# Narrow projection chunk into the down-projection slots (layers 3, 4); last transposes of the dense stages between the tiles of the piece before; gate function's table loaded at the stage's start

## The chip, the cores and the metric

The kernel runs on one core of a Trainium2 chip. The metric is the device time of one execution in microseconds (us). The engines are TensorE (PE in the rows, with PEld for its weight loads), VectorE (DVE), ScalarE (ACT), GpSimd (POOL) and SyncE (SP), whose queue issues most transfers.

## The reference

A stack of four layers over x of 256 tokens by 1024, all in fp32. Layers 1 and 2 mix tokens with four scans and end in a dense gated stage (layer 1) and eight experts (layer 2). Layers 3 and 4 are alike:

```python
for l in range(DEPTH):                       # layers 3 and 4
    h = rmsnorm_2(x, g_pre_mix[l])
    (c_q, c_kv, k_r, p_in, s_u, s_v, cv_b, cv_c, cv_x,
     gate_logits) = split_cols(h @ w_in[l])
    y_a = mla_branch(c_q, c_kv, k_r, ...) @ w_br_a[l]
    y_b = pool_branch(p_in, ...) @ w_br_b[l]
    y_c = sgu_branch(s_u, s_v, ...) @ w_br_c[l]
    y_d = conv_branch(cv_b, cv_c, cv_x, ...) @ w_br_d[l]
    merged = sum of sigmoid(gate) * y over the four branches
    x = x + rmsnorm_2(merged @ w_out[l], g_post_mix[l])
    h = rmsnorm_2(x, g_pre_ffn[l])
    f = (silu(h @ w_ffn_gate[l]) * (h @ w_ffn_up[l])) @ w_ffn_down[l]
    x = x + rmsnorm_2(f, g_post_ffn[l])
```

The first 416 columns of `w_in` (c_q, c_kv, k_r) are the narrow chunk. The dense stage of layer 1 has the same gated form.

## The kernel before

The 256 tokens are two tiles (T = 2, index `i`) of 128. Most products are made exact enough by splitting: a weight piece of 128x1024 is copied by ScalarE into `w_hi` (`high_to`, `high_parts`), the rest goes by a subtraction into `w_lo`, on VectorE (`low_parts`, `low_range`) or on GpSimd (projection and gate pieces of layers 3 and 4), and TensorE takes three matmuls for each product (`split_product`, lines 946 to 951). There are four places for pieces; a piece can be copied when TensorE has used the piece four before it (`place_used`). The narrow chunk is not split: it goes as plain fp32 (`first_proj`, line 1385).

Weights come in through two ring slots (`ring`, 2 MB each), taken in turn by a list of items written in the order of use; SyncE walks the list (line 740 on) and waits for each item until the item two before it, in the same slot, is done with. Dense stages and experts have a third slot (`third_gu`) and three slots for down weights (`down_w`), which share their memory with the mixers' tiles. In layers 3 and 4 the list begins: narrow chunk (CQ), chunk PI, the up weights (`up`, which wait for the normed x), chunk SV, chunk CC. SV goes into the slot of the narrow chunk and waits for its last matmul.

TensorE in `mixers2`: transposes of the normed x and narrow matmuls by tile (`tile_starts`), chunk PI, the pooling matmuls (lines 1500 to 1502, after PI's banks are evicted), chunk SV, transposes of the latents (line 1509 on), chunk CC, and so on. ScalarE in `mixers2` (line 1965 on) evicts the narrow banks, copies SV's first two pieces (`high_to(M + 6)`), evicts PI, copies two more, evicts the pooling bank. VectorE makes the norms of the latents. GpSimd makes the low halves of PI, loads gains and small weights (`sgu_w` among them, line 868), then makes the low halves of SV and CC.

A dense stage (`ffn`, on TensorE line 1221) runs over NF = 11 chunks of 256 hidden columns. Chunk c: transposes of the hidden rows of chunk c-1 (line 1232), four pieces of gate and up weights, then two pieces of down weights with the hidden rows of chunk c-1 as stationary operand. ScalarE copies the transposed rows (`fhT_hi`, line 1882) and VectorE makes their low part (`fhT_lo`); then ScalarE applies the gate function (line 1894) and VectorE forms the product (line 2830). A twelfth round (c = NF) has only transposes and the last two down pieces.

The functions that the change touches, and what calls them:

## Time and profile before

| | us |
|---|---|
| median of 3 runs | 2511.67 |
| lowest, highest | 2508.75, 2514.28 |
| the profiled execution's own time | 2509.98 |
| its span | 2508.2 |
| TensorE busy | 2395.4 |
| VectorE busy | 1702.3 |
| ScalarE busy | 1381.8 |
| GpSimd busy | 408.7 |

A row of a timeline begins with the start from the span's beginning and the duration, both in us; then engine, line, operation, output from inputs, shape, count. In square brackets stands the idle time of the engine before it and what ended it. A wait is put down to what came last. Layer 1's dense stage runs from about 312 to 498 us, layer 3's from about 1871 to 2062, layer 4's from about 2309 to 2500; layers 3 and 4 begin at about 1626 and 2069.

### The profile page before, as it was taken

How to read it: one execution, taken by the hardware profiler on the slowest of the kernel's cores; microseconds unless marked ns; L12 is line 12 of the kernel's file. 1: busy time of each engine (PE TensorE's matmuls, PEld its weight loads, DVE VectorE, ACT ScalarE, POOL GpSimd, SP SyncE). 2: the span in 40 equal slices, each digit the busy share in tenths (PEclk: the TensorE clock that was granted, in tenths of full speed). 3: DMA queues.
4: the chain of work that ended last, by engine and by line, in shares of the span. 5: the costliest groups of instructions: out<-in, count | busy, mean ns of one | idle time of the engine just before them, and what ended most of it. 6: DMA issues, size and time to landing. Idle time of an engine off the chain costs nothing.

```text
span 2508.2 us, 31980 instructions
## 1 busy us (share of the span) xinstructions
PE 2395.4 (96%) x11841; PEld 1957.7 (78%) x11841; DVE 1702.3 (68%) x2292; ACT 1381.8 (55%) x1747; POOL 408.7 (16%) x229
## 2 busy tenths in 40 slices
PE   7999999999998999999999999899989989999998
PEld 6986788798866788888888888777768877776886
DVE  4847655466585889889889899874465555356555
ACT  4544354445422788888878887645334444533443
POOL 2156000003540000000000000065500006560000
PEclk9999999999998999999999999999999999999999
DMA  7434475344335999999999999654475625447550
GB/s 228 169 118 163 162 246 186 101 143 152 135 135 185 305 325 363 342 338 367 338 336 368 336 354 350 244 166 143 151 245 183 201 78 166 143 152 242 177 201 34
DMA packets 381876, 549.91 MB, mean 219 GB/s; under 512 B 27268, under 2 KB 283640, under 8 KB 381640
## 3 DMA queue, kind: packets, MB, share of 16 engines
q1 hardware_dynamic: 377392, 535.82, 62.9%
q0 software_dynamic: 4096, 12.11, 1.8%
q8 instruction: 69, 1.13, 0.2%
q10 hardware_dynamic: 288, 0.59, 0.1%
q14 instruction: 31, 0.25, 0.0%
HBM read 547.43 MB, written 1.05 MB: 219 GB/s over the span
## 4 chain that ended last, share of the span: by engine, by line
PE 80%; DVE 12%; DMA 4%; ACT 2%; issue 2%; POOL 0%; SPq 0%; DVEq 0%; ACTq 0%
PE mb L949 14%; PE mb L951 13%; PE mb L950 13%; PE pb L949 8%; PE pb L951 8%; PE pb L950 8%; DMA ring<-in_w_in 3%; PE pb L1446 2%; DVE w_lo L2772 2%; PE mb L1314 1%; PE pb L1069 1%; PE pb L1391 1%; PE mb L1096 1%; DVE merged L2258 1%; ACT w_hi L1759 1%
## 5 line engine op out<-in xcount | busy, mean ns | idle before, releaser
L2772 DVE TENSOR_TENSOR w_lo<-ring,w_hi 128x1024 fp32r<-128x1024 f32 x444 | 534.7, 1222 | 218.7 <-ACT w_hi L1759 169.0
L794 POOL TENSOR_TENSOR w_lo<-ring,w_hi 128x1024 fp32r<-128x1024 f32 x152 | 370.0, 2462 | 1443.8 <-DVE xn L2602 809.8
L1759 ACT ACTIVATE w_hi<-ring 128x1024 fp32r<-128x1024 f32 x340 | 348.4, 1054 | 316.2 <-PE pb L951 113.5
L949 PE MATMUL mb<-w_hi,hT_hi 128*128 128x512 f32 x1232 | 493.8, 401 | 7.6 <-DVE w_lo L2772 7.0
L951 PE MATMUL mb<-w_lo,hT_hi 128*128 128x512 f32 x1232 | 482.3, 391 | 0.0
L949 PE MATMUL pb<-w_hi,hT_hi 128*128 128x512 f32 (+1 forms) x928 | 354.7, 382 | 11.2 <-DVE low_rows L2772 6.5
L2772 DVE TENSOR_TENSOR w_lo<-down_w,w_hi 128x1024 fp32r<-128x1024 f32 x242 | 293.7, 1223 | 86.9 <-ACT w_hi L1759 79.2
L951 PE MATMUL pb<-w_lo,hT_hi 128*128 128x512 f32 (+1 forms) x928 | 345.3, 372 | 0.0
L950 PE MATMUL pb<-w_hi,low_rows 128*128 128x512 f32 (+1 forms) x928 | 345.1, 372 | 0.0
L1915 ACT ACTIVATE w_hi<-ring 128x1024 fp32r<-128x1024 f32 x256 | 268.8, 1057 | 29.8 <-PE mb L951 24.5
L949 PEld LDWEIGHTS mb<-w_hi,hT_hi 128*128 128x128 f32 x1232 | 232.1, 188 | 58.5 <-DVE w_lo L2772 12.4
L950 PE MATMUL mb<-w_hi,xg_lo 128*128 128x512 f32 x704 | 275.2, 391 | 0.0
L951 PEld LDWEIGHTS mb<-w_lo,hT_hi 128*128 128x128 f32 x1232 | 231.9, 188 | 50.0
L949 PEld LDWEIGHTS pb<-w_hi,hT_hi 128*128 128x128 f32 x928 | 178.7, 193 | 45.3 <-DVE low_rows L2772 6.4
L1915 ACT ACTIVATE w_hi<-down_w 128x1024 fp32r<-128x1024 f32 x176 | 187.0, 1062 | 41.1 <-PE mb L951 36.9
L950 PE MATMUL mb<-w_hi,low_rows 128*128 128x512 f32 x528 | 206.3, 391 | 0.0
L951 PEld LDWEIGHTS pb<-w_lo,hT_hi 128*128 128x128 f32 x928 | 178.2, 192 | 30.4
L950 PEld LDWEIGHTS pb<-w_hi,low_rows 128*128 128x128 f32 x928 | 179.0, 193 | 28.6 <-issue 1.0
L2772 DVE TENSOR_TENSOR w_lo<-third_gu,w_hi 128x1024 fp32r<-128x1024 f32 x132 | 159.4, 1222 | 38.1 <-ACT w_hi L1759 30.6
L950 PEld LDWEIGHTS mb<-w_hi,xg_lo 128*128 128x128 f32 x704 | 133.0, 189 | 24.9
L949 PE MATMUL mb<-w_hi,fhT_hi 128*128 128x512 f32 x352 | 137.6, 391 | 0.0
L951 PE MATMUL mb<-w_lo,fhT_hi 128*128 128x512 f32 x352 | 137.3, 390 | 0.0
(490 smaller groups left out, 3604.6 us busy)
## 6 DMA issues: line engine op xcount, KB each, us to landing
ring<-in_moe_w SPq DMA_DIRECT2D x128, 1024.0 KB, 9.1
ring<-in_w_in SPq DMA_DIRECT2D x50, 2048.0 KB, 8.0
down_w<-in_moe_w SPq DMA_DIRECT2D x88, 1024.0 KB, 12.1
third_gu<-in_moe_w SPq DMA_DIRECT2D x48, 1024.0 KB, 10.9
down_w<-in_w_ffn_down SPq DMA_DIRECT2D x22, 1024.0 KB, 9.9
ring<-in_w_out SPq DMA_DIRECT2D x8, 2048.0 KB, 7.9
ring<-in_ffn_w SPq DMA_DIRECT2D x16, 1024.0 KB, 7.9
ring<-in_w_ffn_gate SPq DMA_DIRECT2D x16, 1024.0 KB, 5.4
```

Of the source, the lines that this page charges most:

```text
L794: nc.gpsimd.tensor_tensor(w_lo[:, m % NPIECE], source[m][0], w_hi[:, m % NPIECE].bitcast(F32), ALU.subtract).then_inc(pool_split, 1)
L949: mm(o, a_hi, hi, start=start, stop=False)
L950: mm(o, a_lo, hi, start=False, stop=False)
L951: return mm(o, a_hi, lo, start=False, stop=stop)
L1069: ins = mm(bank[:], yT[:, b % 2, kk, i * P:(i + 1) * P], w[:, kk, h * 512:(h + 1) * 512], start=kk == 0, stop=kk == 1)
L1096: ins = mm(banks[i][:, h * w:(h + 1) * w], probs[:, h, at:at + P], v(j, h), start=n == 0, stop=n == len(parts) - 1)
L1314: ins = mm(mb[2 + half][:, (k % 4) * P:(k % 4 + 1) * P], xn[:, i, k * P:(k + 1) * P], sel[:, i], start=i == 0, stop=i == T - 1)
L1391: ins = mm(bank[:, 0:n], hT[:, k, i * P:(i + 1) * P], wv[:, k], start=k == 0, stop=k == KD - 1)
L1446: ins = mm(bank[:], src[:, kk, i * P:(i + 1) * P], w[:, kk, h * 512:(h + 1) * 512], start=kk == 0, stop=kk == n_k - 1)
L1759: f(w_hi[:, m % NPIECE], src, ACT.Copy).then_inc(w_hi_ready, 1)
L1915: f(w_hi[:, n % NPIECE], expert_piece(c, q), ACT.Copy).then_inc(e_hi_ready, 1)
L2772: return tt(dst, src, hi.bitcast(F32), ALU.subtract)
```

## The change

In layers 3 and 4 the narrow chunk no longer takes a ring slot. It is loaded into the second and third down slots (`narrow_cq`), as an item of its own behind PI; in layer 4 it waits for the last split of layer 3's dense stage. SV is now the second ring item, and the up weights stand between SV and CC. All later items of the two layers take the other slot than before. `first_proj` waits for the new transfer, and GpSimd loads `sgu_w`, whose place shares memory with the narrow chunk, after the narrow matmuls.

In the three dense stages the two down pieces of the last chunk but one are taken tile by tile: the first tile's matmuls of both pieces, then the transposes of the last chunk's hidden rows, then the second tile's matmuls. The transposed rows are copied out by tile, with semaphores of their own for the first tile (`first_hi`, `first_lo`). At the beginning of the stage ScalarE applies the gate function to one column of a constant.

```diff
@@ -333,6 +333,7 @@
         fhT_hi = sb("fhT_hi", [P, 2, S], F32R)
         fhT_lo = sb("fhT_lo", [P, 2, S], F32R)
         xg_lo = sb("xg_lo", [P, KD, P], F32R)
+        narrow_cq = down_w[:].rearrange("p s n -> p (s n)")[:, DN_W:DN_W + KD * 416].rearrange("p (k n) -> p k n", k=KD)
         mrow_all = merged[:, 0, 0:2 * S].rearrange("p (k s) -> p k s", k=2)
         mrow = mrow_all[0:NH]
 
@@ -444,6 +445,7 @@
         stored = sem("stored")
         dve_step = sem("dve_step")
         squares, xn_ready = sem("squares"), sem("xn_ready")
+        cq_in, first_hi, first_lo = sem("cq_in"), sem("first_hi"), sem("first_lo")
         ffn_x, down_read, tile_norm, hT_turned, second_turned = (sem(s) for s in (
             "ffn_x", "down_read", "tile_norm", "hT_turned", "second_turned"))
         half_ready, half_turned, tile_down = sem("half_ready"), sem("half_turned"), sem("tile_down")
@@ -646,13 +648,11 @@
             L = 2 + l
             B = BK[L]
             w_in = a["w_in_2"][l]
-            for c, (lo, n, js) in enumerate(CHUNKS2):
-                if c:
-                    split_item(L, ("proj", c), w_in, lo)
-                    if c == 1:
-                        items.append(("up", l))
-                else:
-                    add_item((L, "proj", c), ring_slot(), [by_k(w_in, lo, n)], (filled, B.filled(("proj", c, len(js) - 1))))
+            split_item(L, ("proj", 1), w_in, CHUNKS2[1][0])
+            items.append(("cq", l))
+            split_item(L, ("proj", 2), w_in, CHUNKS2[2][0])
+            items.append(("up", l))
+            split_item(L, ("proj", 3), w_in, CHUNKS2[3][0])
 
             def gates2(b, *hs_):
                 for h in hs_:
@@ -762,6 +762,12 @@
                     for col, n in NARROW:
                         sp.dma_start(narrow_w[:, :, at:at + n], a["w_in"][L][:, col:col + n].rearrange("(k p) n -> p k n", p=P)).then_inc(narrow_in, 16)
                         at += n
+                    continue
+                if item[0] == "cq":
+                    l = item[1]
+                    if l:
+                        sp.wait_ge(*low_done(FFN[1] + ALL_PIECES - 1))
+                    sp.dma_start(narrow_cq, a["w_in_2"][l][:, CQ:CQ + 416].rearrange("(k p) n -> p k n", p=P)).then_inc(cq_in, 16)
                     continue
                 if item[0] == "up":
                     l = item[1]
@@ -864,7 +870,7 @@
                 for aa in range(2):
                     for b_ in range(2):
                         pool.dma_start(pool_w[64 * b_:64 * b_ + 64, aa, :], a["pool_w_2"][l, 2 * aa + b_]).then_inc(pool_in_sem, 16)
-                pool.wait_ge(second_turned, 2 * l + 2)
+                pool.wait_ge(filled, BK[L].filled(("proj", 0, 1)))
                 pool.dma_start(sgu_w, a["sgu_w_2"][l].rearrange("g i j -> i g j")).then_inc(sgu_in, 16)
                 low_parts(MIX[L] + 4, MIX[L] + 16)
                 load_gain(n + 1, a["g_post_mix_2"][l])
@@ -1224,16 +1230,22 @@
 
                 for c in range(NF + 1):
                     g = u * NF + c
-                    if c:
+                    def turn_chunk(n):
                         for i in range(T):
-                            pe.wait_ge(h_ready, T * g - T + i + 1)
+                            pe.wait_ge(h_ready, T * n - T + i + 1)
                         for kk in range(2):
                             for i in range(T):
                                 ins = turn(mb[2][:, kk * S + i * P:kk * S + (i + 1) * P], fh[:, i, kk * P:(kk + 1) * P], ident)
                         ins.then_inc(ht_mm, 1)
+
+                    if 0 < c < NF:
+                        turn_chunk(g)
                     if c == NF:
-                        pe.wait_ge(ht_ready, g)
                         for i in range(T):
+                            if i == 0:
+                                pe.wait_ge(first_lo, u + 1)
+                            else:
+                                pe.wait_ge(ht_ready, g)
                             it = slice(i * P, (i + 1) * P)
                             for kk in range(2):
                                 m = FFN[u] + pieces(NF) + kk
@@ -1248,7 +1260,7 @@
                                     ins.then_inc(tile_down, 1)
                         continue
                     for n, (pc, q) in enumerate(PIECE_LIST):
-                        if pc != c:
+                        if pc != c or (c == NF - 1 and q >= GU_PIECES):
                             continue
                         if u == 0 and c == 0 and q == 1:
                             turn_half(0, 1)
@@ -1273,6 +1285,21 @@
                                     ins = split_product(pb[2 * i + h][:], fhT_hi[:, kk, it], fhT_lo[:, kk, it], m,
                                                         slice(h * 512, (h + 1) * 512), c == 1 and kk == 0, False)
                         ins.then_inc(w_used, 1)
+                    if c == NF - 1:
+                        pe.wait_ge(ht_ready, g)
+                        for i in range(T):
+                            it = slice(i * P, (i + 1) * P)
+                            for kk in range(2):
+                                m = FFN[u] + pieces(c) + GU_PIECES + kk
+                                if i == 0:
+                                    pe.wait_ge(*low_done(m))
+                                for h in range(2):
+                                    ins = split_product(pb[2 * i + h][:], fhT_hi[:, kk, it], fhT_lo[:, kk, it], m,
+                                                        slice(h * 512, (h + 1) * 512), False, False)
+                                if i == T - 1:
+                                    ins.then_inc(w_used, 1)
+                            if i == 0:
+                                turn_chunk(g + 1)
 
             def logits(half):
 
@@ -1385,7 +1412,8 @@
             def first_proj(l, i, bank, ks):
 
                 lo, n, _ = CHUNKS2[0]
-                wv = weights((2 + l, "proj", 0))[:, 0:KD * n].rearrange("p (k n) -> p k n", k=KD)
+                wv = narrow_cq
+                pe.wait_ge(cq_in, 16 * (l + 1))
                 for k in ks:
                     pe.wait_ge(hT_turned, 4 * l + 2 * i + k // 4 + 1)
                     ins = mm(bank[:, 0:n], hT[:, k, i * P:(i + 1) * P], wv[:, k], start=k == 0, stop=k == KD - 1)
@@ -1874,12 +1902,23 @@
 
             def ffn(u):
                 F = FFN[u]
+                act.wait_ge(ident_in, 16)
+                f(small[:, 158:159], ident[:, 0:1], ACT.Silu)
                 for c in range(NF + 1):
                     g = u * NF + c
                     if c:
                         high_to(F + min(pieces(c) + 3, ALL_PIECES))
                         act.wait_ge(ht_mm, g)
-                        f(fhT_hi[:].rearrange("p k s -> p (k s)"), mb[2][:], ACT.Copy).then_inc(ht_hi, 1)
+                        if c == NF:
+                            for i in range(T):
+                                if i:
+                                    act.wait_ge(*place_used(F + pieces(NF) - 1))
+                                    act.wait_ge(first_lo, u + 1)
+                                it = slice(i * P, (i + 1) * P)
+                                f(fhT_hi[:, :, it], mb[2][:].rearrange("p (k s) -> p k s", k=2)[:, :, it],
+                                  ACT.Copy).then_inc(ht_hi if i else first_hi, 1)
+                        else:
+                            f(fhT_hi[:].rearrange("p k s -> p (k s)"), mb[2][:], ACT.Copy).then_inc(ht_hi, 1)
                     if c < NF:
                         high_to(F + pieces(c + 1) + 1)
                         if c == 0:
@@ -2818,8 +2857,18 @@
                     if c:
                         low_parts(u, at, min(pieces(c) + 3, ALL_PIECES))
                         at = min(pieces(c) + 3, ALL_PIECES)
-                        v.wait_ge(ht_hi, g)
-                        low(fhT_lo[:].rearrange("p k s -> p (k s)"), mb[2][:], fhT_hi[:].rearrange("p k s -> p (k s)")).then_inc(ht_ready, 1)
+                        if c == NF:
+                            for i in range(T):
+                                if i:
+                                    v.wait_ge(ht_hi, g)
+                                else:
+                                    v.wait_ge(first_hi, u + 1)
+                                it = slice(i * P, (i + 1) * P)
+                                low(fhT_lo[:, :, it], mb[2][:].rearrange("p (k s) -> p k s", k=2)[:, :, it],
+                                    fhT_hi[:, :, it]).then_inc(ht_ready if i else first_lo, 1)
+                        else:
+                            v.wait_ge(ht_hi, g)
+                            low(fhT_lo[:].rearrange("p k s -> p (k s)"), mb[2][:], fhT_hi[:].rearrange("p k s -> p (k s)")).then_inc(ht_ready, 1)
                     if c < NF:
                         low_parts(u, at, pieces(c + 1) + 1)
                         at = pieces(c + 1) + 1
```

## Rows read from the trace of the kernel before

**Rows 1.** page, part 1: busy time of the span, by engine (us, share, instructions)

```profile
PE 2395.4 (96%) x11841; PEld 1957.7 (78%) x11841; DVE 1702.3 (68%) x2292; ACT 1381.8 (55%) x1747; POOL 408.7 (16%) x229
```

**Rows 2.** waits of TensorE, whole span: us in total, times, longest

```profile
PE mb L1500 <- ACT u_ret L1696: 7.7, 2, 4.2
PE mb L1232 <- DVE u_z L2830: 4.6, 3, 1.5
PE pb L949 <- DVE fhT_lo L2772: 4.2, 3, 1.4
```

**Rows 3.** chain that ended last, layer 3's start: start us, us, what

```profile
1641.46 11.91 DMA ring<-in_w_in
```

**Rows 4.** timeline, tail of layer 3's dense stage: start, us, engine, line [idle before]

```profile
2048.73 0.39 PE L949 MATMUL pb<-w_hi,fhT_hi 128*128 128x512 f32 x1
2049.44 0.48 DVE L2830 SCALAR_TENSOR_TENSOR u_z<-mb,small,xs 128x256 f32<-128x256 f32 x1 [0.46 <-ACT xs L1894]
2050.39 1.23 DVE L2772 TENSOR_TENSOR w_lo<-down_w,w_hi 128x1024 fp32r<-128x1024 f32 x1 [0.47 <-ACT w_hi L1759]
...
2054.18 0.60 PE L1232 MATMUL mb<-cst,u_z 128*128 128x128 f32 x4
2056.18 0.50 PE L949 MATMUL pb<-w_hi,fhT_hi 128*128 128x512 f32 x1 [1.41 <-DVE fhT_lo L2772]
```

**Rows 5.** timeline, layer 1's dense stage, first chunk; one row of layer 3's

```profile
319.11 1.28 ACT L1894 ACT_TABLE_LOAD   x1 [3.22 <-PE mb L951]
320.00 0.39 PE L951 MATMUL mb<-w_lo,hT_hi 128*128 128x512 f32 x1
320.40 0.84 ACT L1894 ACTIVATE xs<-mb,small 128x256 f32<-128x256 f32 x2
321.93 0.63 PE L1232 MATMUL mb<-cst,u_z 128*128 128x128 f32 x4 [1.55 <-DVE u_z L2830]
322.32 0.47 PE L949 MATMUL mb<-w_hi,hT_hi 128*128 128x512 f32 x1
...
1876.54 1.06 ACT L1759 ACTIVATE w_hi<-ring 128x1024 fp32r<-128x1024 f32 x1 [2.22 <-PE mb L951]
```

**Rows 6.** timeline, layer 3: second projection chunk's end, third's start

```profile
1653.39 2.00 ACT L1759 ACTIVATE w_hi<-ring 128x1024 fp32r<-128x1024 f32 x2 [11.41 <-DMA ring<-in_w_in]
1655.30 1.07 ACT L1696 ACTIVATE u_ret<-pb 128x512 f32<-128x512 f32 x2
1656.51 0.40 PE L1500 MATMUL mb<-cst,u_ret 128*64 128x128 f32 x2 [4.19 <-ACT u_ret L1696]
...
1671.41 0.60 PE L1509 MATMUL mb<-cst,u_ret 128*128 128x128 f32 x4
```

**Rows 7.** timeline, layer 4: the same two places on TensorE

```profile
2098.77 0.43 PE L1500 MATMUL mb<-cst,u_ret 128*64 128x128 f32 x2 [3.48 <-ACT u_ret L1696]
...
2112.12 0.60 PE L1509 MATMUL mb<-cst,u_ret 128*128 128x128 f32 x4
```

**Rows 8.** windows, layer 3: us, five engines' busy (x), granted clock, DMA, GB/s

```profile
1658.00:1660.00 2.00, 2.00 (x15) 1.67 (x13) 1.97 (x3) 0.75 (x2) 2.00 (x2) 0.50 0.32 118
```

**Rows 9.** DMA issues and first narrow matmuls, layer 3, then layer 4

```profile
1610.60 1.01 SPq L781 DMA_DIRECT2D ring<-in_w_in  x2
ring<-in_w_in SPq DMA_DIRECT2D x1, 1664.0 KB, 6.8
1628.22 5.11 PE L1391 MATMUL pb<-ring,hT 128*128 128x416 f32 x12
...
2070.93 5.62 PE L1391 MATMUL pb<-ring,hT 128*128 128x416 f32 x12
```

**Rows 10.** timeline, layer 3: GpSimd (POOL), and one op of VectorE beside it

```profile
1646.37 0.81 POOL L868 DMA_DIRECT2D ch_in<-in_sgu_w  x1
1654.53 9.44 POOL L794 TENSOR_TENSOR w_lo<-ring,w_hi 128x1024 fp32r<-128x1024 f32 x4 [7.35 <-ACT w_hi L1759]
...
1664.33 2.26 DVE L2124 TENSOR_TENSOR small<-small 128x2 f32<-128x2 f32 x1
```


## The prediction

> **What bounds the kernel now.** I read four views in this order. The page comes first: TensorE is busy 96% of the span [rows 1], so an edit pays only where it closes a gap on TensorE or raises its clock. Next the waits of TensorE over the whole span: each gap with what ended it. Three lines of that view belong to code that the diff touches [rows 2]: the pooling matmuls of layers 3 and 4 wait for ScalarE's eviction into u_ret (7.7 us, twice), the transposes of the dense stages wait for VectorE's gate product (4.6 us over 3 first chunks), and the last down matmuls wait for the low part of the transposed rows (4.2 us over 3 tails). The rest of the waits (norms, the attention, the experts) is untouched. Third, the chain in order of time says why the first of these exists: in layer 3 a transfer of a projection chunk lies on the path, 11.91 us from its issue at 1641.46 [rows 3]; layer 4 has the same. Last, the timeline around each place gives the instructions to count with. The reader is to see that all three gaps are short waits at the seams of stages, and that the third chunk's transfer, not any engine, makes the largest.
>
> **Part 1, the narrow chunk out of the ring (layers 3, 4).** Before, the narrow chunk holds one of two ring slots, and the third chunk (SV) can be requested only when the narrow matmuls have ended: the issue stands at 1641.46 [rows 3]. ScalarE works in order and reaches the split of SV's first pieces before the eviction of the second chunk (PI). It idles 11.41 us for the transfer, splits two pieces in 2.00, and only then evicts PI's two banks in 1.07; TensorE, which was through with PI, waits 4.19 us [rows 6]. After, SV is requested beside PI and the narrow chunk some 30 us earlier, and ScalarE splits its first pieces as PI's places come free, while PI's matmuls run. Then the last PI bank is evicted right after its last matmul: half of 1.07, so 0.54, and I allow 0.2 for two signals. The gap becomes 0.73. Layer 3 gains 4.19 - 0.73 = 3.46; layer 4, with a gap of 3.48 [rows 7], gains 2.75.
>
> Layer 3 has a second term. After its gap the granted clock reads 0.50 of full speed, the 1.2 GHz level [rows 8]. From the first pooling matmul to the next transposes TensorE needs 1671.41 - 1656.51 = 14.90 us in layer 3 [rows 6] and 2112.12 - 2098.77 = 13.35 in layer 4 [rows 7], for the same instructions. TensorE had idled 4.19 us in the one and 3.48 in the other. With a gap of 0.73 I expect the faster value in both: 1.55 more. Bounds: 0 (the clock falls all the same) and 1.55; I take 1.55, since 0.73 lies far under the 3.48 that kept the clock. Part 1: 3.46 + 1.55 + 2.75 = 7.76.
>
> What it adds. The narrow transfer now stands second in SyncE's queue. In layer 3 both first transfers are issued at 1610.60 within 1.01 us and the narrow one, then first, landed 6.8 us after its issue [rows 9]. PI in front of it is 2048 KB against 1664, so at most 6.8 x 2048 / 1664 = 8.4 us by the same rate; one after the other that is 1610.6 + 8.4 + 6.8 = 1625.8. Its first matmul starts at 1628.22 [rows 9], so it has 2.4 us to spare, and costs nothing. In layer 4 the narrow transfer gets a new wait, for the last split of layer 3's dense stage. Queued behind it on SyncE are SV, the up weights and chunk 4; who waits for it is TensorE's narrow matmuls. That split ends at 2050.39 + 1.23 = 2051.62 [rows 4], the data land at about 2058.4, the first matmul is at 2070.93 [rows 9]: 12.5 us to spare. SV follows within 8.4 us (an estimate from the same rate) in both layers, at 1634 and 2067, ahead of PI's matmuls. On GpSimd's queue the spatial weights now wait for the narrow matmuls instead of the last transposes; behind that stand the low halves of SV and chunk 4. GpSimd comes to this transfer at 1646.37 [rows 10], nearly 5 us after the narrow matmuls ended [rows 3], so the wait is met already. All later ring chunks take the other slot, in the same order and with the same distance of two: nothing.
>
> GpSimd's splits of SV move forward too and now run beside VectorE's latent norms. In layer 3 an op on 128x2 elements takes 2.26 us beside GpSimd's four splits (9.44 us together) [rows 10], where one on 128x256 takes 0.48 without them [rows 4]. The Trainium skill (SBUF — State Buffer, "SBUF: two separate sides") has a rule that speaks against moving them: a VectorE op with two SBUF inputs and a GpSimd op that reads SBUF lock one another out for a whole instruction. The trace agrees with it in the 2.26 us. What it can cost is worked out as a rival below.
>
> **Part 2, the last transposes between the two tiles (3 dense stages).** Before, the transposes start at 2054.18, ScalarE and VectorE copy them out, and the first down matmul is at 2056.18: 2.00 us, of them 1.41 waiting [rows 4]. Where other work follows at once, transposes to next matmul take 322.32 - 321.93 = 0.39 [rows 5]. So the gap is worth 1.61 (1.41 at least). After, the second tile's 12 matmuls stand behind the transposes. In the old tail 24 such matmuls run from 2048.73 to 2054.18, so 12 take 2.73 us, more than the 2.00 that copying out and signals took for both tiles; now it is one tile's half. Covered. The transposes move forward to 2048.73 + 2.73 = 2051.46; the rows that they turn are written at 2049.44 + 0.48 = 2049.92 [rows 4]: 1.5 us to spare. The last weight piece is split at 2051.62, its matmuls come after 2054. The second tile's copy waits for the old matmuls (about 2054.6) and has the first tile's 2.73 us as cover; ScalarE's next-layer splits and the sums of squares are queued behind that copy, with no loss, since these also wait for the first tile. If that cover were gone, the old 1.61 would be back. Everything behind the tails starts from the two tiles' ends, which both move: 3 x 1.61 = 4.83.
>
> **Part 3, the table early (3 dense stages).** The load takes 1.28 us at 319.11 and both gate functions follow at 320.40. The last matmul of the second tile starts at 320.00 and ends at 320.39 [rows 5]; without the load the first function would have run while TensorE worked, and the second would start at about 320.43 (end plus signal) instead of 320.40 + 0.84 / 2 - 0.05 = 320.77 as the pair now overlaps. So only 0.35 is on the path, not 1.28: 3 x 0.35 = 1.05, bounds 0 and 3.84. The moved load and its one-column function delay a weight split by at most 1.5 us; in layer 3 ScalarE idles 2.22 there [rows 5], and that piece is used only after the transposes at 321.93. Without that cover it would cost up to 1.5. The Trainium skill (ScalarE: Activation LUTs, "What ACT_TABLE_LOAD costs") adds a drain of about 1.38 us to the load; by it the gain would be (0.35 + 1.38) x 3 = 5.2. The trace disagrees: the function starts 0.01 after the load ends [rows 5], so the sum stays.
>
> **Sum.** 7.76 + 4.83 + 1.05 = 13.64. The profiled execution took 2509.98 us (its span is 2508.2), so 2496.3. The median of the three runs is 1.69 above that execution; counted from the median, 2498.0, which is my prediction. A change under 0.2%, some 5 us, can't be told from none here.
>
> **Rivals.**
> A. The wait of part 1 returns as another. Place: the latent transposes of layer 3 or 4, which need VectorE's norms. By the lock above VectorE loses at most the time that GpSimd works, 9.44 us. TensorE gets to these transposes at 1671.41 - 5.01 = 1666.4. For: VectorE is stretched there now. Against: it was stretched there by the same four splits before, and TensorE waited nothing at 1671.41 [rows 6]; these splits start earlier now. If all of part 1 is lost, 5.88 stays: 2505.8.
> B. Layer 3 still falls to half clock, or a second small wait eats as much: 12.1 gained, 2499.6.
> C. Parts 2 and 3 don't do what they say: a second table load before the first gate function, and transposes that wait as before because the gate product comes over 1.5 us later than its row. 7.76 stays: 2503.9. With A as well, nothing stays: 2511.7.
> D. Slower: the narrow chunk lands late. Place: the first narrow matmul of layers 3 and 4. Price: one for one beyond 2.4 and 12.5 us. It decides the sign once both layers together lose over 13.6 us beyond what is spare, and shows as slower from 18.6: 2517. For: it is second in the queue, or behind a new wait. Against: layer 3 would need a landing of about 31 us after the issue if it had to lose it all, against 6.8 in the row.
>
> **Chances.** Forecast 0.62, A 0.12, B 0.10, C 0.05, A with C 0.05, D 0.06. The range 2493 to 2506 takes in A, B and C, and below the forecast the upper bound of the table (2.8 more) and 2 us of spread between runs. Faster by over 0.2%: forecast, B, C and most of A (its 5.88 is close to the bound), 0.85; within 0.2%: 0.09; slower: 0.06.
>
> **What would show it.** The wait of the pooling matmuls under 1 us in both layers, and layer 3's stretch to the next transposes near 13.35; ScalarE without a wait for SV; no wait for the low part in the three tails, with the transposes 2.7 us after the gate matmuls; three table loads beside the short function and none before the first gate function. Wrong would be: a wait at the narrow matmuls, a new VectorE wait at the latent transposes, or a half clock after PI.

## The result, and the profile after

| | before | changed |
|---|---|---|
| median, beside each other | 2512.95 us (4 executions) | 2489.38 us (2488.02 to 2493.76, 4 executions) |
| ratio | | 0.9918, interval 0.9899 to 0.9938 |
| profiled execution | 2509.98 us (span 2508.2) | 2488.17 us (span 2486.3) |
| granted TensorE clock, mean of that execution | 0.981 | 0.984 |

The change is faster, as forecast, but by 21 to 24 us where 13.6 were forecast: 2489.38 lies 3.6 us below the low end of my range.

Page, part 1, of the changed kernel, then two lines of TensorE's waits over its whole span (us in total, times, longest):

```profile
PE 2386.1 (96%) x11841; PEld 1950.4 (78%) x11841; DVE 1718.9 (69%) x2295; ACT 1383.9 (56%) x1753; POOL 410.7 (17%) x229
```
```profile
PE mb L1528 <- ACT u_ret L1724: 1.5, 2, 0.8
PE mb L1238 <- DVE u_z L2879: 3.5, 3, 1.2
```

The pooling's wait fell from 7.7 to 1.5 us, the transposes' wait for the gate product from 4.6 to 3.5, and the line for fhT_lo (4.2) is gone [rows 2]. That is 11.5 us of waits. TensorE's busy time fell by 9.3 us as well [rows 1], with the same 11841 matmuls, so these ran at a higher clock (0.984 against 0.981 in the mean). I had booked 1.55 us for that.

Timeline of the changed kernel around the pooling of layer 3 and, in the last two rows, of layer 4 (start, us, engine, line):

```profile
1636.86 1.06 ACT L1787 ACTIVATE w_hi<-ring 128x1024 fp32r<-128x1024 f32 x1 [2.31 <-PE pb L957]
1643.60 0.60 ACT L1724 ACTIVATE u_ret<-pb 128x512 f32<-128x512 f32 x1 [3.02 <-PE pb L957]
1644.96 0.60 ACT L1724 ACTIVATE u_ret<-pb 128x512 f32<-128x512 f32 x1 [0.76 <-PE pb L957]
1645.70 0.40 PE L1528 MATMUL mb<-cst,u_ret 128*64 128x128 f32 x2 [0.78 <-ACT u_ret L1724]
1659.03 0.60 PE L1537 MATMUL mb<-cst,u_ret 128*128 128x128 f32 x4
2075.97 0.43 PE L1528 MATMUL mb<-cst,u_ret 128*64 128x128 f32 x2 [0.69 <-ACT u_ret L1724]
2089.32 0.60 PE L1537 MATMUL mb<-cst,u_ret 128*128 128x128 f32 x4
```

ScalarE splits SV's first piece at 1636.86 when TensorE frees a place; the 11.41 us wait for the transfer is gone [rows 6]. The gap is 0.78 and 0.69 us (forecast 0.73). From the pooling to the next transposes it is 13.33 us in layer 3 and 13.35 in layer 4 (forecast 13.35 for both), so layer 3 did not fall to half clock there: rival B did not come. The transposes wait for no norm: rival A did not come.

The narrow transfer in the same timeline: its issue (SPq) and the first narrow matmul, in layer 3, then in layer 4. The second fence has the DMA view's rows of its landing, layer 3's window first (last number: us from issue to landing).

```profile
1603.50 0.57 SPq L770 DMA_DIRECT2D down_w<-in_w_in  x1
1620.69 5.46 PE L1419 MATMUL pb<-down_w,hT 128*128 128x416 f32 x12
2033.69 0.37 SPq L770 DMA_DIRECT2D down_w<-in_w_in  x1
2051.29 5.20 PE L1419 MATMUL pb<-down_w,hT 128*128 128x416 f32 x12
```
```profile
down_w<-in_w_in SPq DMA_DIRECT2D x1, 1664.0 KB, 11.8
...
down_w<-in_w_in SPq DMA_DIRECT2D x1, 1664.0 KB, 6.8
```

It lands at 1603.50 + 11.8 = 1615.3, 5.4 us ahead of its use, in layer 3 and 10.8 ahead in layer 4 (forecast 2.4 and 12.5): rival D did not come.

The tail of layer 3's dense stage, then the first chunk of layer 1's:

```profile
2033.50 0.60 PE L1238 MATMUL mb<-cst,u_z 128*128 128x128 f32 x4
2033.85 0.48 PE L955 MATMUL pb<-w_hi,fhT_hi 128*128 128x512 f32 x1
2034.13 0.38 ACT L1918 ACTIVATE fhT_hi<-mb 128x256 fp32r<-128x256 f32 x1 [1.73 <-PE mb L1238]
2036.89 0.38 ACT L1918 ACTIVATE fhT_hi<-mb 128x256 fp32r<-128x256 f32 x1 [2.37 <-PE pb L957]
```
```profile
311.90 1.28 ACT L1906 ACT_TABLE_LOAD   x1
313.20 0.20 ACT L1906 ACTIVATE small<-cst 128x1 f32<-128x1 f32 x1
316.07 0.47 ACT L1933 ACTIVATE xs<-mb,small 128x256 f32<-128x256 f32 x1 [1.72 <-PE mb L957]
317.37 0.47 ACT L1933 ACTIVATE xs<-mb,small 128x256 f32<-128x256 f32 x1 [0.82 <-PE mb L957]
318.50 0.63 PE L1238 MATMUL mb<-cst,u_z 128*128 128x128 f32 x4 [1.17 <-DVE u_z L2879]
```

In the tail the next matmul starts 0.35 us after the transposes, where it took 2.00 [rows 4]. In the first chunk the table is in place 2.7 us ahead of its function, and the transposes wait 1.17 us instead of 1.55 [rows 5]: rival C did not come.

**Matmul by matmul.** But for the three tails that part 2 reorders, both traces have the same matmuls in the same order. So the lead of the changed kernel (how much earlier it starts a matmul) can be read at each one, from the start times in the trace. At the edited places it grows by 5.20 us at layer 3's start (forecast 5.01), 3.17 at layer 4's (2.75), 1.64, 1.67 and 1.71 at the three tails (1.61 each) and 0.34, 0.33 and 0.36 at the three tables (0.35 each): 14.4 us against a sum of 13.64. The other 7.5 of the 21.9 us between the two spans come and go in code that nobody edited, above all 3.6 us in layer 3's attention. There the granted clock falls to half (1.2 GHz) in the trace of before and not in the other.

So two theories. **Clock**: the rest is half-clock time behind TensorE's waits, partly because part 1 took TensorE's idleness away, partly the draw of one execution. **Elsewhere**: the change speeds up something that the places don't show. The experiments run both kernels again, take each part alone, and fill waits with matmuls.

### The profile page after: what moved, and what is told of

It reads as the page before. It is cut to its first block, busy times and chain, and to the rows that moved or that the text cites. A ratio compares the mean times of both kernels' runs of the same rounds, so it can differ in the third digit from the quotient of the medians.

```text
span 2486.3 us, 31992 instructions
## 1 busy us (share of the span) xinstructions
PE 2386.1 (96%) x11841; PEld 1950.4 (78%) x11841; DVE 1718.9 (69%) x2295; ACT 1383.9 (56%) x1753; POOL 410.7 (17%) x229
## 4 chain that ended last, share of the span: by engine, by line
PE 81%; DVE 11%; DMA 3%; ACT 2%; issue 2%; POOL 0%; SPq 0%; DVEq 0%; ACTq 0%
PE mb L955 13%; PE mb L957 13%; PE mb L956 13%; PE pb L955 9%; PE pb L957 9%; PE pb L956 9%; DMA ring<-in_w_in 2%; PE pb L1474 2%; DVE w_lo L2811 2%; PE pb L1075 1%; PE mb L1341 1%; DMA down_w<-in_moe_w 1%; PE pb L1419 1%; PE mb L1102 1%; DVE merged L2297 1%
## 5 line engine op out<-in xcount | busy, mean ns | idle before, releaser
L956 PEld LDWEIGHTS pb<-w_hi,low_rows 128*128 128x128 f32 x928 | 178.4, 192 | 28.5 <-issue 1.0
## 6 DMA issues: line engine op xcount, KB each, us to landing
third_gu<-in_moe_w SPq DMA_DIRECT2D x48, 1024.0 KB, 10.8
```

The source lines that it names most:

```text
L956: mm(o, a_lo, hi, start=False, stop=False)
```

## The experiments

Each ratio is to the kernel before in the same rounds on the same chip. Four stretches, each between the same two matmuls (those that start at 1640.21 and 1680.04, 1740.08 and 1800.07, 2085.16 and 2110.08, 2190.08 and 2230.04 in the trace of before), tell where a kernel's time is; the numbers are the windows' lengths in each kernel's trace.

| kernel | median us | ratio, interval | layer 3: start | attention | layer 4: start | attention |
|---|---|---|---|---|---|---|
| before | 2512.95 | 1 | 39.83 | 59.99 | 24.92 | 39.96 |
| changed | 2489.38 | 0.9918, 0.9899 to 0.9938 | 34.86 | 56.35 | 22.15 | 41.30 |
| before_again | 2512.21 | 0.9993, 0.9981 to 1.0005 | 40.14 | 59.55 | 27.28 | 43.05 |
| after_again | 2494.66 | 0.9913, 0.9892 to 0.9934 | 34.85 | 59.84 | 22.13 | 42.71 |
| part1 | 2499.66 | 0.9949, 0.9929 to 0.9968 | 34.86 | 56.59 | 22.15 | 39.76 |
| parts23 | 2503.48 | 0.9962, 0.9946 to 0.9978 | 39.81 | 59.91 | 28.10 | 42.72 |
| part2 | 2511.62 | 1.0000, 0.9987 to 1.0013 | 41.44 | 59.71 | 28.31 | 43.12 |
| part3 | 2510.81 | 0.9995, 0.9977 to 1.0012 | 41.76 | 59.75 | 27.28 | 43.21 |
| before_fill | 2513.59 | 1.0008, 0.9993 to 1.0022 | 40.29 | 59.33 | 27.65 | 42.75 |
| before_fill2 | 2497.93 | 0.9937, 0.9920 to 0.9953 | 38.60 | 57.78 | 24.78 | 38.11 |
| fill_both_again | 2498.76 | 0.9953, 0.9936 to 0.9971 | 38.00 | 56.21 | 25.38 | 38.10 |
| fill_l3 | 2507.06 | 0.9986, 0.9973 to 1.0000 | 37.82 | 59.40 | 27.48 | 42.75 |
| fill_l4 | 2508.68 | 0.9988, 0.9974 to 1.0003 | 41.67 | 59.85 | 24.53 | 42.85 |
| before_held | 2503.42 | 0.9960, 0.9945 to 0.9975 | 37.89 | 59.34 | 24.50 | 43.02 |
| part2_held | 2496.29 | 0.9929, 0.9911 to 0.9947 | 37.97 | 56.13 | 24.51 | 39.76 |
| after_warm | 2492.54 | 0.9925, 0.9907 to 0.9944 | 34.84 | 56.36 | 22.15 | 38.14 |
| after_held | 2486.26 | 0.9892, 0.9874 to 0.9910 | 34.84 | 54.98 | 22.14 | 41.13 |
| after_held_again | 2483.75 | 0.9898, 0.9878 to 0.9919 | 34.88 | 54.79 | 22.15 | 42.89 |

**Both kernels again.** No edit.

before_again:

> The kernel before, once more. Open is why the change saved 21.8 us of span where the three edited places, measured between the same TensorE instructions, saved 14.4. Clock theory: the other 7.4 us lie in stretches at the 1.2 GHz level after waits that nothing edits (layer 1's start, the scans, the experts' start, the attention of layer 3), and whether a given wait is followed by half clock varies from execution to execution: this profile then has another set of such stretches than the first one (13 inside the span, 92 us), and stretches of unedited code differ from the first profile by 1 to 2 us each, some up and some down, 3 to 6 us in sum. Carry theory: the change makes these stretches shorter in every execution, by transfers or splits that come earlier: then this profile agrees with the first one within 0.5 us in each stretch. Ratio to before by either: 1.000 within 0.0015.

after_again:

> The changed kernel, once more, as the second sample. Clock theory: the edited places save the same 14.4 us as in the first profile within 0.5 us (1.6 and 0.35 in each dense stage, 5.2 and 3.2 at the start of layers 3 and 4), and the unedited stretches differ from its first profile by 1 to 2 us each; ratio near 0.992. Carry theory: unedited stretches as in its first profile, 7 us shorter than before's.

The gain repeats: 0.9913. In before_again, unedited stretches differ from the first profile by up to 3 us, as the clock theory wanted: layer 4's attention took 43.05 us at a clock of 0.92, and 39.96 at 1.00 in the first. The same changed code took 2497.8 us of span in this profile and 2486.3 in the first. Windows on layer 3's attention (us; busy time of PE, PEld, DVE, ACT, POOL, each with its number of instructions; granted clock; DMA share; GB/s), first profile, then second:

```profile
1727.73:1784.08 56.35, 54.77 (x263) 41.37 (x262) 31.17 (x50) 26.46 (x54) 29.37 (x12) 1.00 0.39 134
```
```profile
1731.48:1791.32 59.84, 58.01 (x263) 44.19 (x262) 31.42 (x50) 26.45 (x54) 29.33 (x12) 0.94 0.37 126
```

Of the 3.49 us between them, 3.24 are busy time of TensorE with the same 263 matmuls, at a clock of 0.94 instead of 1.00. Up to TensorE's last matmul the trace's clock records have it at half clock for 71.7 us in the one and 102.4 in the other; in the kernel before, for 92.2 and 109.2. So the two first profiles that I compared were a lucky draw for the changed kernel.

**The parts alone.** Edits: the change's own hunks; part1 has only the narrow chunk's, parts23 only the two dense-stage ones, part2 only the order of the last transposes, part3 only the early load. A line of each:

```diff
+                    sp.dma_start(narrow_cq, a["w_in_2"][l][:, CQ:CQ + 416].rearrange("(k p) n -> p k n", p=P)).then_inc(cq_in, 16)
...
+                            if i == 0:
+                                turn_chunk(g + 1)
...
+                f(small[:, 158:159], ident[:, 0:1], ACT.Silu)
```

part1:

> Only the narrow chunk in the down slots with its order of items and waits; dense stages as before. My sum: 7.8 us, by the profile 8.4 (5.2 in layer 3, 3.2 in layer 4). Clock theory: layers 1 and 2, whose code is that of before, may differ by some us in the profile, in either direction, and the ratio is 0.9955 to 0.998. Carry theory: layers 1 and 2 as before to 0.5 us, and the attention of layer 3 (3.6 us in the changed kernel) comes with this part: 12 us, ratio 0.995 or less.

parts23:

> Only the dense stages' edits: transposes between the tiles and the table at the stage's start. My sum: 5.9 us, by the profile 6.0 (1.67 and 0.34 in each of three stages), ratio 0.9976. Clock theory: beside that some us up or down in unedited stretches. Carry theory: layer 1's scans and the start of the experts come out 3 to 5 us shorter, as in the changed kernel, and the attention of layer 3 as before: ratio about 0.996.

part2:

> Only the order of the last transposes in the three dense stages is changed. The trace of both parts together showed 1.65, 1.67 and 1.71 us less at these places. Theory 1, it adds as it stands: 5.0 us faster than the kernel before, about 2507.5. Theory 2, the shorter stage ends also spare half-clock time in the executions' mean: 6 to 8 us, about 2505.

part3:

> Only the early loading of the gate function's table in the three dense stages. The traces showed 0.33 to 0.49 us less at each: 1.05 to 1.3 us faster than the kernel before, about 2511.3. The Trainium skill's page "ScalarE: Activation LUTs" ("What ACT_TABLE_LOAD costs") counts a drain of the engine with each load; if that were taken off TensorE's path too, it would be some 5 us: about 2507.5.

part1 gives 12.8 us (1 - 0.9949, times 2512) and parts23 9.5, together 22.3: the whole gain, with intervals of 4 to 5 us either way on each. part1 is above its local sum of 7.76, which would be a ratio of 0.9969, just outside its interval; parts23's 5.88 is inside its own. Both ratios are those of the carry theory. But the stretch that it rests on for part1, layer 3's attention, is 56.59 us in part1 and 59.84 in after_again, which has the same edit; and parts23's trace does not show layer 1's scans shorter. part3's 1 us can't be told from none. The surprise is part2: each of its three places gained 1.7 us in the trace of both parts, yet alone it is not faster. Its pooling waits were longer than in the kernel before (10.1 us for the two instead of 7.7):

```profile
PE mb L1522 <- ACT u_ret L1718: 10.1, 2, 5.5
```

A transfer sets the end of these waits, and it varies: 3.2 to 6.0 us in layer 3 and 3.3 to 4.6 in layer 4 over the six traces in which the place is neither edited nor filled. In part2's trace layer 3's start is 41.44 us against 40.78 in the mean of these six, and layer 4's 28.31 against 27.23: that takes 1.7 of its 5 us. The clock can account for what is missing: its mean over part2's 12 executions is 0.9762, against 0.9790 over 29 of the kernel before. By these figures part2 spends 2 x 0.0028 x 2511 = 14 us more at half clock, which costs 7 us at most (an estimate). Why its clock was lower stays open.

**Filling the waits.** Matmuls of the identity into a free bank keep TensorE busy while the wait itself stays:

```diff
+            def warm(n):
+                for _ in range(n):
+                    mm(mb[3][:, 0:P], ident, ident, start=True, stop=True)
...
+                warm(28)
                 acted(B, ("proj", 1, 1))
```

before_fill:

> The kernel before, with one thing added: in layers 3 and 4, 28 matmuls of the identity with itself into a bank that is free there, right after the latent piece's matmuls and before the pooling's wait for its weights (4.19 and 3.48 us of idle TensorE in the kernel before). The wait stays, the idleness goes; nothing else is changed. Theory 1, the clock: part of what the narrow piece's new place gained was that TensorE is no longer idle there, so its granted clock stays at 2.4 GHz behind the wait (before: 14.90 us against 13.35 for the stretch behind layer 3's wait, and some 2.4 to 3.2 us at layer 4 where the clock fell). Then this kernel keeps the wait's length, shows full clock behind it in both layers, and is 2 to 5 us faster than the kernel before, 2507.5 to 2510.5. Theory 2, only the wait's length counts and the clock makes up for it elsewhere (as much half clock later as is saved here): within 1 us of the kernel before.

after_warm:

> The changed kernel with matmuls of the identity with itself, into a bank that is free there, ahead of five waits of 4 to 7 us: 48 at the start of layer 2, 40 and 45 at the starts of layers 3 and 4's attention, 22 before the turns of the post-mixing of layers 3 and 4. Theory 1, the clock: the differences between executions of one kernel (span 2486.3 and 2497.8 us for the changed kernel, with 71.7 and 102.4 us at half clock) are made behind waits like these, so with TensorE busy there the half-clock total falls by 20 to 50 us and the time by 8 to 13 us against the changed kernel: 2479 to 2484. Theory 2, the half clock only moves to other waits, and the filling runs over the end of some wait: no faster than the changed kernel, 2492 to 2497.

Both fillings were too long. 28 matmuls took 6.35 us, 0.227 each, which is 2.2 and 2.9 us more than the waits of the first trace (in before_fill's own, the filling ends some 2 and 3 us after the eviction that it waits for); it cost nothing all the same (ratio 1.0008). after_warm ran 12.0 us over five waits, by its trace (40.5 us of filling in 28.5 of waits), and was as fast as the changed kernel (0.9925). Its half-clock total fell to 37.5 us, as theory 1 wanted; its time did not fall. Something had paid for 5 and for 12 us. So I sized the fillings: before_fill2 has `warm(14 if l else 17)` in the place above, the held kernels have these in after_warm's five places, and before_held and part2_held also those of before_fill2:

```diff
+                if L:
+                    warm(29)
                 turn_jobs(B, 0, xn, lambda i: (xn_ready, 4 * L + i + 1))
...
+                warm(29 if l else 26)
                 x_turn(l, 0, 0)
...
                 split_by_tile(L, ("wout", 1))
+                warm(16)
```

before_fill2:

> The kernel before with 17 and 14 matmuls of the identity before the pooling of layers 3 and 4 alone (3.9 and 3.2 us; the first try with 28 ran 2.2 and 2.9 us over the waits' ends, 5.1 together, and cost 1 to 2 us in all). Theory 1, part 1's gain has a part that is clock alone: 3 to 4 us faster than the kernel before, about 2507.5. Theory 2, it has none: within 1 us of the kernel before.

before_held:

> The kernel before with TensorE kept busy in seven waits by matmuls of the identity with itself, now at the length that the trace gave them (0.227 us each, 28 took 6.35 us): 29 at the start of layer 2, 26 and 29 at the starts of layers 3 and 4's attention, 16 before each turn of the post-mixing of layers 3 and 4, 17 and 14 before the pooling of layers 3 and 4. The earlier filling took 12.0 us more than its five waits and was as fast as the unfilled kernel. Theory 1, the clock: without that surplus some 11 us come out for the five waits, and 3 to 4 for the pooling waits: about 2497, with under 60 us at half clock. Theory 2, the clock makes up for it elsewhere: 2511.

after_held:

> The changed kernel with the same matmuls in the five waits that it has kept (none before the pooling, where it doesn't wait). Theory 1, the clock: about 2481, and what the change brings beside before_held is its sum without any clock in it, 3.46 + 2.75 + 4.83 + 1.05 = 12.1, up to 14 where the pooling waits are longer than in the first trace (3.2 to 6.0 us in layer 3, 3.3 to 4.6 in layer 4 over the runs so far). Theory 2, what the change gained beyond 13.6 us is not the clock: 19 to 21 us beside before_held.

part2_held:

> The order of the last transposes alone, in the kernel with the seven filled waits. Alone and unfilled it brought nothing (2511.62 against 2510.97), though each of its three places was 1.7 us shorter in the trace. Theory 1, it was cancelled by the clock, which stood at 0.976 there against 0.979 before: filled, it is 4 to 5 us faster than before_held. Theory 2, its gain runs into the pooling waits behind it, whose ends a transfer sets: layer 4's wait was 4.5 us with it against 3.4, so 1 to 3 us faster than before_held.

before_fill2 was 16 us faster than before: far over both theories. before_held was 10 us faster, between its two theories. after_held is under the changed kernel's two medians, as the clock theory wanted, but by 3 and 8 us instead of 11, and not in the same rounds. The held pair differs by 17.2 us, nearer to the second theory's 19 to 21 than to the 12 to 14 of the first. part2_held is 7.1 us faster than before_held: with the waits filled part 2 does pay, about its 5 us (the two intervals just touch). So the clock alone, wait by wait, doesn't do the accounts. The last four runs repeat the double filling, take its two places one by one, and repeat the filled changed kernel.

fill_both_again:

> The kernel before with 17 and 14 matmuls of the identity ahead of the pooling of layers 3 and 4, as in before_fill2, once more: it was 15 us faster than before, where 3 to 4 were expected, though the waits are as long and nothing else is changed. In its trace layer 3's start was 2.0 us shorter than the mean of the unfilled kernels, layer 4's 2.4, layer 3's attention 1.9 and layer 4's 4.3. Theory 1, a half clock behind a pooling wait also sets where the clock falls at later waits of the layer, so all of this comes back: 2499 to 2503. Theory 2, the far part was the luck of six executions: 2507 to 2509.

fill_l3 (`if l == 0: warm(17)` in that place):

> The kernel before with 17 matmuls of the identity ahead of the pooling of layer 3 alone. Theory 1, the clock behind this wait sets where it falls later in the layer: layer 3's start about 2 us shorter, its attention 1.5 to 2.5 shorter (59.7 us between the same matmuls in six unfilled traces, 55 to 58 in most of the others), and 5 to 7 us in all: 2506 to 2508. Theory 2, a local effect alone: 2 us, about 2511.

fill_l4 (`if l == 1: warm(14)`):

> The kernel before with 14 matmuls of the identity ahead of the pooling of layer 4 alone. Theory 1: layer 4's start about 2 us shorter and its attention 1.5 to 4 (42.4 us between the same matmuls in five of six unfilled traces), layer 3's stretches as before (59.7 in its attention), and 5 to 8 us in all: 2505 to 2508. Theory 2, a local effect alone: 2 us, about 2511.

after_held_again:

> The changed kernel with five filled waits once more, as it was the fastest so far (2486.26 against 2492 for the changed kernel). Theory 1, it holds TensorE's clock behind these waits: 2482 to 2489 again, with under 60 us at half clock. Theory 2, the 6 us were the luck of six executions: 2490 to 2494.

Each fill alone gives about its local effect, 3.5 and 3.0 us (intervals that reach to nothing), and its layer's attention did not move (59.40, 42.85), which speaks against theory 1's coupling. Yet both together give 12 to 16. The trace has a reason for part of it: layer 4's attention is 38.1 us in both profiles of the doubly filled kernel and 42.8 in fill_l4. Timeline of fill_l4 there, TensorE's one wait for VectorE in that stretch, and its window (columns as above):

```profile
2188.62 3.90 ACT L1766 ACTIVATE w_hi<-ring 128x1024 fp32r<-128x1024 f32 x4
2189.75 10.74 POOL L794 TENSOR_TENSOR w_lo<-ring,w_hi 128x1024 fp32r<-128x1024 f32 x4 [9.08 <-ACT w_hi L1766]
2190.53 2.14 DVE L2655 TENSOR_TENSOR merged<-merged,gates 128x512 f32<-128x512 f32 x1
```
```profile
PE mb L1487 <- DVE ch_in L2677: 1.5, 1, 1.5
```
```profile
2187.14:2229.99 42.85, 41.40 (x193) 32.53 (x192) 20.91 (x29) 17.50 (x34) 20.16 (x8) 0.92 0.37 129
```

The same timeline and window of fill_both_again, where no such wait is listed, and last the wait and the window of the kernel before:

```profile
2182.80 3.90 ACT L1765 ACTIVATE w_hi<-ring 128x1024 fp32r<-128x1024 f32 x4 [1.08 <-DMA ring<-in_w_in]
2183.64 0.69 DVE L2654 TENSOR_TENSOR merged<-merged,gates 128x512 f32<-128x512 f32 x1
2183.93 11.01 POOL L794 TENSOR_TENSOR w_lo<-ring,w_hi 128x1024 fp32r<-128x1024 f32 x4 [10.19 <-ACT w_hi L1765]
```
```profile
2180.25:2218.35 38.10, 38.10 (x192) 29.84 (x191) 19.15 (x29) 17.48 (x34) 20.49 (x8) 1.00 0.43 145
```
```profile
PE mb L1482 <- DVE ch_in L2670: 1.8, 1, 1.8
```
```profile
2190.08:2230.04 39.96, 38.13 (x192) 29.81 (x191) 21.28 (x29) 17.44 (x33) 20.24 (x8) 1.00 0.41 142
```

In fill_l4 GpSimd's splits start before VectorE's product, which takes 2.14 us beside them. VectorE is late, TensorE waits 1.5 us for it, and the stretch's clock reads 0.92: 41.40 us busy for what takes 38.10. In fill_both_again a chunk landed later, so ScalarE's split waited 1.08 us for it and GpSimd came after VectorE, whose product took 0.69. There is no wait and no half clock: 4.75 us, of them 1.45 the wait and 3.30 the clock, which as I read the traces a later transfer brought; no run moved that transfer alone. The first doubly filled profile has the same (0.98 us, 38.11). In after_held and after_held_again layer 3's attention is 54.8 to 55.0 us, with VectorE busy 29.3 to 29.5 us there instead of 31, and that wait is 0.2 us or not there.

So a far effect has a mechanism that neither theory had: which of VectorE and GpSimd starts first, by less than 1 us, makes or spares a wait of TensorE. All 18 traces bear this out in the attention of both layers. In 31 of the 36 stretches GpSimd starts first, the product takes 2.0 to 2.6 us and TensorE waits 1.3 to 1.95; in five VectorE does, the product takes 0.69 and the wait is 0.2 us or none. The half clock behind the wait is less certain: in 8 of the 31 it did not come, as in the rows of the kernel before (39.96 us at 1.00, with a wait of 1.8).

The mechanism accounts for 4.7 of the doubly filled kernels' 12 to 16 us and, in layer 3, for 4.4 of the held pair's 17.2 (59.34 against 54.98). The doubly filled kernels gain as well in layer 3's attention, 57.78 and 56.21 us against 59.40 in fill_l3; there the wait is the same 1.4 us in all three and only the clock differs (0.97, 1.00, 0.94). Why the transfer was later with both fills I did not trace, nor why the clock stayed up in layer 3.

after_held_again is the fastest, 2483.75 us. Theory 1 had 2482 to 2489, and with after_held it confirms a version 1.0 and 1.1% faster than before. That it beats the changed kernel too (0.8 and 0.9%) is likely and not shown: the two never ran in the same rounds, and their intervals overlap.

## Why the forecast was right in sign and too small

- **Part 1, the waits: right.** With TensorE held busy the two starts take 38.08 and 24.80 us (means of four traces each: fill_l3 or fill_l4, before_fill2, fill_both_again, before_held). With part 1 they take 34.86 and 22.14. So the waits were worth 3.22 and 2.66, where I had 3.46 and 2.75.
- **Part 1, the clock: the step that failed.** I wrote "I expect the faster value in both: 1.55 more", from one trace in which layer 4's wait of 3.48 us kept the full clock. Over six traces with the place unedited and unfilled, the starts average 40.78 and 27.23 us. Filling alone brings them to 38.08 and 24.80: 2.70 and 2.43, so 5.1 of clock (and of the scatter of these waits) instead of 1.55. Layer 4's share, which I had at nothing, is there in five of six traces: the one from which I predicted was the lucky sixth. Windows on layer 4's start: before (the profile that I predicted from), before_again, fill_both_again.

```profile
2085.16:2110.08 24.92, 21.44 (x148) 19.21 (x147) 6.93 (x31) 7.58 (x9) 17.73 (x15) 1.00 0.70 227
```
```profile
2082.09:2109.37 27.28, 23.94 (x149) 21.55 (x147) 6.83 (x31) 7.58 (x9) 18.55 (x14) 0.87 0.74 246
```
```profile
2075.31:2100.69 25.38, 24.57 (x176) 22.49 (x175) 6.74 (x31) 7.58 (x9) 17.52 (x14) 1.00 0.70 223
```

  before_again idled 3.34 us there, less than before's 3.48, and fell to 0.87 all the same, with 2.5 us more busy time for the same work. The length of a wait in one trace did not tell whether the clock would fall. The Trainium skill (TensorE: Matmul & The Clock Gate, "HAM oscillation — how this bites in real kernels") says that waits for a transfer between stretches of work slow TensorE's clock again and again, at a price of half of the slow time. The traces agree on the price: 0.87 over 27.28 us is about 7 us at the low level (an estimate from the row), which by that rule costs 3.5 at most; the row shows 2.5. They also show that not every such wait is followed by it: the first row has 1.00.
- **Parts 2 and 3: right at their places.** 1.64, 1.67, 1.71 against 1.61; 0.33 to 0.36 (0.35 to 0.37 in after_again) against 0.35. My sum took it that these add to the whole time as they stand; part2 alone, at 1.0000, shows that they need not. The covers held: the second tile's copy came at 2036.89, inside the first tile's matmuls. The table's price was 0.35 on the path and not a drain.
- **The sum.** 5.88 + 5.13 + 5.02 + 1.03 = 17.1 us in the mean, a ratio of 0.9932, against 20.6 and 21.9 measured (ratios 0.9918 and 0.9913). So the failed step is 3.6 of the 8.6 us by which the first median lies under my forecast: with 5.13 in place of 1.55 I would have said 2494.4, still inside the range. The other 4 us are not clear of the noise, as 0.9932 lies inside both measured intervals. What the traces have for them: the changed code's attention in layer 3 was 56.35, 59.84 and, in part1, 56.59, where the six traces with layer 3's pooling unedited and unfilled lie at 59.55 to 59.99. That is 2 us in the mean, by half clock behind the VectorE wait. fill_l3 (59.40) and before_held (59.34) show that sparing the idleness at the pooling does not do it by itself, so whether it follows from the change stays open, and with it some 4 us of the gain. One rival is untested: by the counter that deals out the ring slots, the later items take the other slot in layer 3 alone; in layer 4, where two items have dropped out of the count, each has the slot that it had before, not the other one as I wrote. No run separates this from the rest of part 1.
- **The clock over all executions** bears the step out: its mean is 0.9783 over 23 executions of the kernel before and 0.9812 over the 6 of after_again. That is 2 x 0.0029 x 2500 = 14.5 us less at half clock, worth 7.3 us at most (an estimate), where I had 1.55.
- **The range.** I gave 2 us for the spread between executions, from three of them. Twelve of before_again's span 2506.76 to 2517.24 with mean clocks from 0.981 down to 0.977. The second set of the changed kernel had its median at 2494.66, inside the range, the first at 2489.38 outside: with half-clock time that differs by 31 us between two profiles of one code, 2493 was too near as a low end.

## What to carry to other kernels

A wait of TensorE costs its length and then, often, half clock behind it: here the clock added about 5 us (with the scatter of the waits in it) to 5.9 us of waits. One trace can't show it, since the same wait is followed by full or half clock from execution to execution. Take two or three profiles of the kernel before, and compare stretches between the same matmuls, with the granted clock beside them, before pricing a wait or claiming what an edit brought. Where a wait can't be removed, matmuls without use that are a little shorter than the wait recovered the clock's part here, and more than it when both places were filled; sized too long they gave it back.

## What the runs showed of the hardware

- VectorE and GpSimd can hold each other up for several us at no cost, or for 1.5 us at a high one: what counts is whether TensorE waits behind them. In the changed kernel GpSimd's first splits now run beside VectorE's latent norms, and an op on 128x4 elements takes 6.38 us, where it took 0.29 before (in after_again it took 0.17, and an op two behind it 5.15). TensorE never waited for it here. In the attention, a product later by 1.45 us made a wait of that length, and the half clock that followed in fill_l4 made it 4.75. The first row is of the kernel before, the others of the changed one:

```profile
1645.60 0.29 DVE L2123 TENSOR_SCALAR small<-small 128x4 int32<-128x4 int32 x1
...
1638.07 6.38 DVE L2162 TENSOR_SCALAR small<-small 128x4 int32<-128x4 int32 x1
1639.62 4.79 POOL L800 TENSOR_TENSOR w_lo<-ring,w_hi 128x1024 fp32r<-128x1024 f32 x2
```

- A transfer that landed 1 us later went with a stretch 4.75 us shorter, because GpSimd then came after VectorE's product and not before it.
- The same transfer of SV's chunk, issued at the same place of the code, ended TensorE's wait in layer 3 after 3.2 to 6.0 us in the six traces that had it; the first alone showed 4.19. How soon it landed went with the issue of the next transfer, chunk CC's: over both layers of the seven traces that have neither part 1 nor a filling of both places (before, before_again, parts23, part2, part3, fill_l3, fill_l4), SV landed 12.4 to 13.8 us after its issue where CC was issued 0.42 or 0.43 us behind it (5 places), and 10.9 to 12.2 where it was 0.6 to 1.3 behind (9 places). The cause was not tested.
